# Half of the z projection moved into the normalisation, and the order of the masks, the scan's steps and the time-step chain changed

**Trace summary.** How to read it: one execution, slowest core, us unless ns; L and a number is a source line. 1 busy time by engine, 2 the same in 40 slices (tenths; PEclk the granted TensorE clock), 3 DMA queues, 4 the chain that set the end, 5 groups by cost and what they waited for, 6 DMA issues and landing times.

```text
span 1439.7 us, 22875 instructions; the slowest of 8 cores (1423.5 to 1439.7 us)
## 1 busy us (share of the span) xinstructions
PE 1278.2 (89%) x7236; PEld 521.1 (36%) x7236; DVE 832.2 (58%) x1386; ACT 868.6 (60%) x1081; POOL 110.7 (8%) x187
## 2 busy tenths in 40 slices
PE   2788988888988989989888988897888999999997
PEld 1344444323333323323322333332223444444443
DVE  1576852766766776676686677676652222332257
ACT  5466652777887887878687778687773312211122
POOL 2200000000000001000100000001001000010022
PEclk9999999999999999999999999998879999999999
DMA  9841673311221132131221011015106931153264
GB/s 232 141 81 48 110 146 92 82 36 45 64 51 57 38 62 63 39 76 36 43 67 36 34 61 36 34 61 94 45 4 127 234 57 18 15 74 29 92 219 159
DMA packets 117636, 109.35 MB, mean 76 GB/s; under 512 B 67984, under 2 KB 96016, under 8 KB 117520
## 3 DMA queue, kind: packets, MB, share of 16 engines
q1 hardware_dynamic: 65376, 83.51, 18.6%
q0 software_dynamic: 52144, 24.38, 14.5%
HBM read 103.81 MB, written 28.44 MB: 92 GB/s over the span
## 4 chain that ended last, share of the span: by engine, by line
PE 68%; ACT 12%; DVE 7%; issue 7%; DMA 5%; SPq 0%; DVEq 0%; ACTq 0%; POOL 0%; POOLq 0%
PE ps L311 15%; PE ps L1032 10%; PE ps L1020 8%; PE ps L1038 7%; ACT spF L1072 6%; PE ps L396 5%; PE ps L1089 4%; PE ps L1253 4%; PE ps L1222 4%; PE ps L1227 4%; PE ps L317 3%; PE ps L377 3%; DMA wst<-w_in 2%; ACT wtb L1072 2%; DMA xmore<-x 1%
## 5 line engine op out<-in xcount | busy, mean ns | idle before, releaser
L1072 ACT ACTIVATE wtb<-ps 128x1024 bf16<-128x1024 f32 (+2 forms) x320 | 284.8, 895 | 109.0 <-PE ps L1020 78.0
L311 PE MATMUL ps<-hT,wst 128*128 128x512 bf16 x1152 | 263.2, 383 | 14.5 <-DMA yn_feat<-ynst 4.4
L1020 PE MATMUL ps<-qT,kT 64*128 64x512 bf16 (+3 forms) x1280 | 213.1, 365 | 32.6 <-ACT spD L1072 12.4
L1072 ACT ACTIVATE spF<-ps 128x1024 bf16<-128x1024 f32 x192 | 185.7, 1026 | 37.9 <-PE ps L1020 36.4
L311 PEld LDWEIGHTS ps<-hT,wst 128*128 128x128 bf16 x1152 | 112.9, 99 | 153.0 <-issue 23.5
L396 PE MATMUL ps<-hT,wst 128*128 128x512 bf16 x512 | 161.3, 393 | 4.8 <-DVE ynst L944 4.6
L1236 ACT ACTIVATE gs<-ps,bgate 128x512 f32<-128x512 f32 x64 | 44.0, 687 | 172.1 <-PE ps L311 139.8
L1038 PE MATMUL ps<-Ssum,cb 128*128 128x512 bf16 (+2 forms) x512 | 143.3, 362 | 0.0
L1239 DVE TENSOR_TENSOR tt<-ps,gs 128x512 f32<-128x512 f32 x64 | 44.3, 692 | 157.1 <-ACT gs L1236 157.1
L1057 DVE TENSOR_TENSOR Ssum<-Ssum,spF 128x1024 bf16<-128x1024 bf16 x168 | 115.7, 689 | 14.6 <-DVE Ssum L1057 9.8
L1020 PEld LDWEIGHTS ps<-qT,kT 64*128 64x128 bf16 x1280 | 53.9, 94 | 192.1 <-issue 185.9
(11 more groups left out here) (123 smaller groups left out, 1566.8 us busy)
## 6 DMA issues: line engine op xcount, KB each, us to landing
seg<-cs_rows SPq DMA_DIRECT2D x32, 512.0 KB, 3.7
wst<-w_in POOLq DMA_DIRECT2D x32, 256.0 KB, 5.4
wst<-w_in POOLq DMA_DIRECT2D x5, 1024.0 KB, 13.0
region<-x SPq DMA_DIRECT2D x8, 512.0 KB, 13.6
xmore<-x SPq DMA_DIRECT2D x8, 512.0 KB, 14.0
sz_rows<-zst SPq DMA_DIRECT2D x16, 256.0 KB, 2.8
xs_rows<-xst SPq DMA_DIRECT2D x16, 256.0 KB, 3.3
xsc<-xs_rows SPq DMA_DIRECT2D x16, 256.0 KB, 3.0
```

The lines of the kernel that those rows point to most:

```text
L311: K.op("pe", lambda e, c=c: e.matmul(ps[bank][:], lhsT=wt[:, c, coff:coff + 128], rhs=hT[:, c, g * 512:(g + 1) * 512], start=(c == 0), sto ...
L1020: K.op("pe", lambda e, a_=a_, pr=pr: e.matmul(ps[b0 + a_][:, q0:512], lhsT=kT[par][pr, c * 128:(c + 1) * 128], rhs=qT[par][pr, qs:qs + nq] ...
L1072: K.op("act", lambda e: e.activation(out=dst, in_=psall[:, b0:b0 + 2, q0:512], func=fn), r=[B_ps[b0], B_ps[b0 + 1]], w=[bd])
```

**Timings so far.**

- time, median of 3 runs (lowest to highest): 1444.27 us (1443.46 to 1447.68)
- the profiled execution: 1441.25 us
- span of its slowest core (all cores): 1439.7 us (1423.5 to 1439.7)
- TensorE (PE) busy: 1278.2 us, 89% of the span
- ScalarE (ACT) busy: 868.6 us, 60%
- VectorE (DVE) busy: 832.2 us, 58%
- GpSimd (POOL) busy: 110.7 us, 8%
- chain that ended last, by engine: PE 68%, ACT 12%, DVE 7%, issue 7%, DMA 5%

**Computes.**

```python
h = rmsnorm(x, norm_pre)
z_ssd, xbc, dt_raw, q, k, v, z_sb, gates = split(h @ w_in)     # 1024 + 1536 + 16 + 4 * 1024 + 2048 columns
xbc = silu(causal_conv4(xbc) + conv_b)                          # per channel, 4 taps
xs, bm, cm = split(xbc)                                         # 1024, 256, 256
dt = softplus(dt_raw + dt_bias); a = -exp(a_log)
y = ssd_scan(xs, dt, a, bm, cm, d_skip)                         # chunked scan
y = gated_group_rmsnorm(y, z_ssd, ssd_norm, groups=2)           # y * silu(z_ssd), then RMS norm per group
o = stick_breaking(q, k, v)                                     # causal attention, log-space cumulative sums
g = sigmoid(gates + b_gate)
merged = g[:, :1024] * (y @ w_ssd_proj) + g[:, 1024:] * ((o * silu(z_sb)) @ w_sb_proj)
return x + rmsnorm(merged @ w_out, norm_post)
```

**Change tried.** Normalisation and z: half 0 of the z weights is loaded ahead of the first block of convolution weights. From tile 5 on, z units of half 0 are projected while x is normalised, two for each of the tiles 5 to 8 and one for each later tile; the nine convolution projections follow from tile 10 on, two or one for each tile. A unit's SiLU and store are emitted one tile later, ahead of the tile's eviction. z is stored by half tiles from four buffers of 512 columns, where two of 1024 columns stood. The convolution stage keeps the 16 units of half 1, fewer for each block.

Time-step chain: its VectorE part is split off and emitted one block later, the two steps that follow are one block later each, and two copies go from VectorE to ScalarE.

Loop: the mask of a diagonal block is emitted one group later in the second phase and two groups later in the first one, instead of right after the block's softplus or exp. The scan's second-phase list has 10 entries for 14; the two steps on the decay rows (sub, lim) of the next chunk stand in the first phase now, and the last eviction of a chunk at the head of the next chunk's list. The background projections get other budgets.

```diff
@@ -453,7 +453,7 @@
     cs_dr = nc.dram_tensor("cs_rows", [256, 128], F32).ap()
     B_csd = Buf()
     sz_dr = nc.dram_tensor("sz_rows", [L, 1024], BF16).ap()
-    B_szd = [Buf() for _ in range(NT)]
+    B_szd = [[Buf(), Buf()] for _ in range(NT)]
     xs_dr = nc.dram_tensor("xs_rows", [L, 1024], BF16).ap()
     B_xsd = [[Buf(), Buf()] for _ in range(8)]
     bt_dr = nc.dram_tensor("bt_rows", [L, 256], BF16).ap()
@@ -483,8 +483,10 @@
     B_acc = [Buf(), Buf()]
     xcT = [sb("xcT%d" % i, [128, L], BF16) for i in range(2)]
     B_xcT = [Buf(), Buf()]
-    zst = [sb("zst%d" % i, [128, 1024], BF16) for i in range(2)]
-    B_zst = [[Buf(), Buf()] for _ in range(2)]
+    zst = [sb("zst%d" % i, [128, 512], BF16) for i in range(4)]
+    B_zst = [Buf() for _ in range(4)]
+    zn = [0]
+    zlate = []
     xst = [sb("xst%d" % i, [128, 8, 128], BF16) for i in range(4)]
     B_xst = [Buf() for _ in range(4)]
 
@@ -530,15 +532,23 @@
         proj_feat(wt, bw, (cbk % 4) * 128, g, bank)
         copy_op(eng, xraw[xi][:, 3 + g * 512:3 + (g + 1) * 512], ps[bank][:], [B_ps[bank]], [B_xraw[xi][g]])
 
-    def z_unit(u):
-        t, hf = u // 2, u % 2
-        bank = 6 + hf
+    def z_mm(t, hf):
+        k_ = zn[0] % 4
+        bank = 6 + zn[0] % 2
+        zn[0] += 1
         proj_tok(wz, [B_wz[hf]], hf * 512, 512, t, ps[bank][:], bank)
-        zs, bz = zst[t % 2], B_zst[t % 2]
-        K.op("act", lambda e: e.activation(out=zs[:, hf * 512:(hf + 1) * 512], in_=ps[bank][:], func=AF.Silu),
-             r=[B_ps[bank]], w=[bz[hf]])
-        if hf == 1:
-            K.dma("sp", sz_dr[t * 128:(t + 1) * 128, :], zs[:], r=bz, w=[B_szd[t]])
+        zlate.append((t, hf, k_, bank))
+
+    def z_out():
+        while zlate:
+            t, hf, k_, bank = zlate.pop(0)
+            K.op("act", lambda e, k_=k_, bank=bank: e.activation(out=zst[k_][:], in_=ps[bank][:], func=AF.Silu),
+                 r=[B_ps[bank]], w=[B_zst[k_]])
+            K.dma("sp", sz_dr[t * 128:(t + 1) * 128, hf * 512:(hf + 1) * 512], zst[k_][:], r=[B_zst[k_]], w=[B_szd[t][hf]])
+
+    def z_unit(t, hf):
+        z_mm(t, hf)
+        z_out()
 
     def ident(cbk):
         xr, a_ = xraw[cbk % 3], acc[cbk % 2]
@@ -604,6 +614,8 @@
              r=[B_dts], w=[B_dts])
         K.op("act", lambda e: e.activation(out=dts[:, 3, :, :], in_=dts[:, 2, :, :], func=AF.Ln, bias=1.0, scale=1.0),
              r=[B_dts], w=[B_dts])
+
+    def dt_soft2():
         K.op("dve", lambda e: e.tensor_scalar(out=aneg, in0=aneg, scalar1=-1.0, scalar2=None, op0=ALU.mult),
              r=[B_aneg], w=[B_aneg])
         K.op("dve", lambda e: e.scalar_tensor_tensor(out=dts[:, 4, :, :].rearrange("p t h -> p (t h)"),
@@ -627,8 +639,7 @@
              r=[B_ps[6]], w=[B_exa])
         K.op("act", lambda e: e.activation(out=exa[:, 2, :, :].rearrange("p t h -> p (t h)"), in_=ps[7][:, 0:256], func=AF.Exp),
              r=[B_ps[7]], w=[B_exa])
-        K.op("dve", lambda e: e.tensor_copy(out=dts[:, 0, :, :].rearrange("p t h -> p (t h)"), in_=ps[6][:, 0:256]),
-             r=[B_ps[6]], w=[B_cs, B_dts])
+        copy_op("act", dts[:, 0, :, :].rearrange("p t h -> p (t h)"), ps[6][:, 0:256], [B_ps[6]], [B_cs, B_dts])
 
     def dt_rows():
         K.op("dve", lambda e: e.tensor_tensor(out=dkeep[:, 0, :, :], in0=dts[:, 0, :, :], in1=dts[:, 1, :, :], op=ALU.subtract),
@@ -639,8 +650,7 @@
             K.op("pe", lambda e, k_=k_: e.transpose(
                 out=ps[6][:, k_ * 128:(k_ + 1) * 128], in_=dts[:, 0, k_ * 8:(k_ + 1) * 8, :].rearrange("p t h -> p (t h)"),
                 identity=CF(CI_ID)), r=[B_cs, B_cf], w=[B_ps[6]])
-        K.op("dve", lambda e: e.tensor_copy(out=csT, in_=ps[6][:, 0:256].rearrange("p (k l) -> p k l", k=2)),
-             r=[B_ps[6]], w=[B_csT] + B_xbuf)
+        copy_op("act", csT, ps[6][:, 0:256].rearrange("p (k l) -> p k l", k=2), [B_ps[6]], [B_csT] + B_xbuf)
         K.dma("sp", cs_dr.rearrange("(k p) l -> p k l", k=2), csT, r=[B_csT], w=[B_csd])
 
     K.op("pool", lambda e: e.memset(mhalf[:], -0.5), w=[B_mhalf])
@@ -654,11 +664,14 @@
     K.dma("sp", convb[:], convb_d, w=[B_convb])
     for t in range(4, NXB):
         a_load(t)
+    K.dma("pool", wz[:, :, 0:512], w_in_v[:, :, 0:512], w=[B_wz[0]])
     xw_blk[0] = load_w([(C_XBC, 512)])
     for i in range(3):
         K.op("pool", lambda e, i=i: e.memset(xraw[i][:, 0:3], 0.0), w=[B_xraw[i][4]])
     a_stats(0)
     a_stats(1)
+    zt = list(range(NT))
+    first9 = [(b, g) for g in range(3) for b in range(3)]
     for t in range(-1, NT):
         if 0 <= t + 2 < NT and t >= 0:
             a_stats(t + 2)
@@ -666,33 +679,40 @@
             a_apply(t + 1)
             if t + 1 + NXB < NT:
                 a_load(t + 1 + NXB)
+        z_out()
         if t >= 0:
             a_evac(t)
         if t == 11:
             K.dma("pool", wz[:, :, 1024:1040], w_in_v[:, :, C_DT:C_DT + 16], r=[B_hT[8]], w=[B_wz[2]])
             xw_blk[1] = load_w([(C_XBC + 512, 512)])
-            for hf in range(2):
-                K.dma("pool", wz[:, :, hf * 512:(hf + 1) * 512], w_in_v[:, :, hf * 512:(hf + 1) * 512], w=[B_wz[hf]])
-        if t >= 4 and t % 4 < 3:
-            proj_g(t % 4, t // 4 - 1, "dve")
+            K.dma("pool", wz[:, :, 512:1024], w_in_v[:, :, 512:1024], w=[B_wz[1]])
+        for _ in range(2 if 5 <= t < 9 else 1 if t >= 9 else 0):
+            z_mm(zt.pop(0), 0)
+        for _ in range(2 if 10 <= t < 13 else 1 if t >= 13 else 0):
+            proj_g(*first9.pop(0), "dve")
+    z_out()
     K.dma("sp", hv[:], hv_d, w=[B_hv])
     K.dma("sp", cf[:], cst_d, w=[B_cf])
     K.dma("sp", bgate[:], bgate_d, w=[B_bgate])
     for cbk in range(3):
         proj_g(cbk, 3, "dve" if cbk == 0 else "act")
+        if cbk == 0:
+            z_unit(zt.pop(0), 0)
     if upto == "A":
         return finish([dump_bf("hT", hT[:], [128, 8, L], B_hT)])
 
-    zq = list(range(32))
+    zq = [(t, 1) for t in range(NT)]
 
     def z_units(n):
         for _ in range(n):
             if zq:
-                z_unit(zq.pop(0))
+                z_unit(*zq.pop(0))
 
     ident(0)
     for i in range(12):
         taps(i)
+        if i == 3:
+            dt_soft2()
         if i + 1 < 12:
             ident(i + 1)
         nb = i + 2
@@ -705,18 +725,17 @@
             trans(i - 1)
             trans_evac(i - 1)
         if 3 <= nb < 12:
-            z_units(1)
             proj_g(nb, 2, "act")
             proj_g(nb, 3, "act")
             z_units(1)
         if i == 0:
             dt_proj()
-            z_units(2)
+            z_units(1)
         elif i == 2:
             dt_soft()
-        elif i == 3:
+        elif i == 4:
             dt_cum()
-        elif i == 4:
+        elif i == 5:
             dt_rows()
         elif i == 7:
             item_load(0)
@@ -725,7 +744,7 @@
             if i == 10:
                 item_load(2)
                 item_load(3)
-            z_units(6)
+            z_units(3)
         silu(i)
     need(("qk", 0, 0))
     need(("v", 0, 8))
@@ -791,10 +810,12 @@
         K.dma("sp", xsc[k_][:], xs_dr[rows, :], r=[B_xsd[b][half] for b in range(8)], w=[B_xsc[k_]])
         K.dma("sp", bct[k_][:], bc_dr.rearrange("k p l -> p k l")[:, :, rows], r=B_bcd, w=[B_bct[k_]])
         K.dma("sp", btk[k_][:], bt_dr[rows, :], r=[B_btd[b][half] for b in range(2)], w=[B_btk[k_]])
-        K.dma("sp", sz[k_][:], sz_dr[rows, :], r=[B_szd[c]], w=[B_sz[k_]])
+        K.dma("sp", sz[k_][:], sz_dr[rows, :], r=B_szd[c], w=[B_sz[k_]])
 
     def heads(ap):
         return ap.rearrange("p (h d) -> p h d", h=8)
+
+    ev_of = {}
 
     def ssd_lists(c):
         k_ = c % 2
@@ -953,15 +974,17 @@
             if c + 1 < NT:
                 load_seg(c + 1)
 
-        pre_ = [[(sub, 0)], [(sub, 1)], [(lim, 0), (lim, 1)]]
+        pre_ = [[(sub, 0)], [(sub, 1)], [(lim, 0)], [(lim, 1)]]
         sp_ = [[(scores,)], [(mscf,)], [(yoff, 0)], [(yoffm, 0)], [(yoff, 1), (xwf,)], [(yoffm, 1)], [(yinit, 0)],
-               [(state, 0)], [(statea, 0)], [(state, 1), (yinit, 1)], [(statea, 1)], [(yadd, 0)], [(yadd, 1)], [(nextload,)]]
-        ex_ = [[], [(expo, 0)], [(expo, 1), (attn, 0)], [(attn, 1), (nextseg,)], [(diag, 0), (prevb, 0)], [(diaga, 0)],
-               [(diag, 1), (prevb, 1)], [(diaga, 1), (gate, 0)], [(gate, 1), (sq, 0)], [(sq, 1)], [(norm, 0), (norm, 1)], [],
-               [(tr,)], [(ev,)]]
+               [(state, 0)], [(statea, 0)], [(state, 1), (yinit, 1)], [(statea, 1)], [(yadd, 0)], [(yadd, 1), (nextload,)]]
         if c == 0:
             sp_ = [[], [], []] + pre_ + sp_
-        return pre_, sp_, ex_
+        else:
+            sp_ = [[(ev_of[c - 1],)]] + sp_ + pre_
+        ex_ = [[], [(expo, 0)], [(expo, 1), (attn, 0)], [(attn, 1), (diag, 0)], [(diaga, 0), (diag, 1)], [(diaga, 1), (gate, 0), (nextseg,)],
+               [(sq, 0), (gate, 1), (prevb, 0)], [(sq, 1), (prevb, 1)], [(norm, 0), (norm, 1)], [(tr,)]]
+        ev_of[c] = ev
+        return sp_, ex_
 
     def run_micro(m):
         pe0 = K.cnt["pe"]
@@ -1071,7 +1094,11 @@
```

(24 more changed lines are left out.)

**Effect.** The kernel now needs 2.8% less time.

The changed kernel takes 1404.54 us (median) beside 1445.63 us for the kernel before, run beside it: a ratio of 0.9715, 95% interval 0.9693 to 0.9736, some 41 us faster. The forecast was 1421 us, with a range of 1404 to 1438.

The account below looks back on a forecast made before the run. The prediction priced both places by TensorE's time, idle in the normalisation and busy 650.49 us of 730 in the loop. About 13 us from the front and 10 us from the loop gave 1421 us, range 1404 to 1438.

Parts of the forecast that it names:

- TensorE waits for VectorE in small pieces: Loop: TensorE, busy 650.49 us of 730, waits for VectorE in small pieces, as the 10.7 us for gn; 10 us counted on.
- most of VectorE's waiting costs TensorE nothing: Loop: most of VectorE's waiting, with 78.5 and 66.7 us before the masks, costs TensorE nothing; gain taken as 10 us.
- Late masks let sums and evictions pass: Loop: masks emitted later let sums and evictions pass on VectorE; part of the 10 us, no size of its own.
- The denser scan steps fit the ten groups of a second phase.: Loop, second phases: the denser scan steps fit the ten groups; part of the 10 us, no size of its own.
- The moved background projections might starve ScalarE in the loop: Loop: part of the strongest way to a slower kernel, with the loop ending near 1452 us; slower was given 0.08.
- The normalisation grows by some 18 us: Front, normalisation: 27.7 us of z units enter, about 9.8 us of idle TensorE takes them in, so it grows some 18 us.
- The convolution stage loses 27.7 us of z and a 6.5 us wait for a store, and gives 3 us back: Front, convolution blocks: 16 z units (27.7 us) and a 6.53 us store wait go; 3 us taken off because VectorE is busy.
- The block of 9.5 us: Front, convolution stage: a block without its second z unit needs about 9.5 us of TensorE, where a block took 11.25.
- The front's sum: Front, normalisation and convolution blocks together: -27.7 - 6.5 + 18 + 3, about -13 us.

**Why the forecast had the direction and the range right, and its sum wrong.**

The forecast said 1421 us, from 13 us to be gained in the front (normalisation and convolution blocks) and 10 us in the loop. Measured were 1404.54 us: the front gave nothing, the loop about 44 us on the slowest core of the kernel before and 40 us by the median of the 8 cores. Two errors of opposite sign kept the time at the edge of the range, half a microsecond inside it; that the range held is luck.

**The main cause.** In the kernel before, the last steps of a scan chunk (norm, transposes, eviction) ran over into the head of the next first phase (logits and softplus), where they stood on VectorE behind masks that wait for ScalarE and beside the decay steps of the next chunk; TensorE, in order, held back the logits for them, and ScalarE, which sets the pace of a first phase, sat idle: 76.6 us in the 16 first phases, 23.0 us after the change. The new scan lists alone, in an otherwise old kernel, do the norm and the transposes in the second phase, the decay steps late in the first one and the eviction as the first step of its head; they give the whole gain: ratio 0.9697 (0.9665 to 0.9729), first phases 313.8 us in all for 365.7, ScalarE idle 27.4 us. Which of the moved steps weighs most was not isolated. Emitting the masks later, alone in the old kernel, leaves the steps there but lets them pass, and gives most of it: 0.9766 (0.9719 to 0.9812), ScalarE idle 38.0 us. The new budgets of the background projections alone give 0.9902 (0.9874 to 0.9930), with ScalarE idle 68.9 us. Lists and late masks cure the same stall, so their gains don't add: taking either out of the changed kernel leaves ratios of 0.9750 and 0.9700, beside 0.9715 with both.

**TensorE waits for VectorE in small pieces, "most of VectorE's waiting costs TensorE nothing", 10 us (loop).** The place was right, the size was the step that failed. The forecast priced the stall by what TensorE waits, as the 10.7 us for the scan's norm (gn). The price is ScalarE's: a first phase needs about 18 us of ScalarE and took 21.6 to 24.1 us in the middle of the loop. One stall is paid three times over: by the transposes' wait for gn, by a background projection's wait for the bank that the late eviction holds (1.61 us in a phase from the middle of the loop), and in some phases by TensorE's clock, which stood at 0.50 for 6.82 us behind 3.08 us in which TensorE was busy 1.78 us. After the change a middle first phase takes 18.8 to 19.3 us at a granted clock of 1.00. The 57.0 us of the first phases were to be had by asking what ends ScalarE's waits in a first phase, not what TensorE waits for over the loop. The Trainium skill says in "Perfetto Trace Analysis", under "Tensor Engine Instruction (MATMUL, LD_WEIGHTS)", that ScalarE, VectorE and GpSimd are strict FIFOs; the trace agrees, since gn starts only once the mask ahead of it has waited 1.40 us for ScalarE, and where the masks come later it starts 0.29 us behind the head of the phase instead of 2.00.

**"Late masks let sums and evictions pass" (loop).** This happened: VectorE's waits ahead of the masks fell from 78.5 and 66.7 us to 14.6 and 13.2. Beside the new lists it is not a gain. TensorE now waits 12.0 us for masks of the second phase (behind its exp), and with the masks put back to their old place in the changed kernel the second phases are 14.7 us shorter, the first ones 10.2 us longer, and the kernel takes 0.9700 of before. In the four pairs of kernels whose loops differ by the late masks alone the second phases are 6.9 to 15.1 us longer with them, and TensorE waits 6.8 to 12.0 us for them; that this wait is the cause of the longer second phases fits in size and was not isolated.

**"The denser scan steps fit the ten groups of a second phase."** Right but for one step, the eviction, which opens the next first phase; it was the heart of the matter, and the forecast gave it no number of its own.

**The moved background projections might starve ScalarE in the loop (part of the way to a slower kernel).** This did not come. The new budgets alone give 0.9902, and with the old budgets in the changed kernel the second phases are 9.5 us longer in all; two of them, where projections of the next heads have to be made up, take 36.2 us each.

**The normalisation grows by some 18 us: 27.7 us of z, less 9.8 us of idle TensorE that takes part of it in (front).** This is the step of the front that failed. The stage grew by 25.8 us: the first convolution block starts at 96.99 us instead of 71.16. TensorE's busy time up to there rose by 28.1 us, close to the forecast's 27.7, but its idle time fell by 2.3 us only (36.65 to 34.39) and not by 9.8. Most of that idle time, 23.1 us before and 25.7 after, lies ahead of the end of the chain's wait for x, while x and the first weights were still under way. Two things were left out. The z weights are loaded ahead, beside x, and the wait for x on the chain ends at 31.2 us instead of 26.5; no run moved the z weights alone, so that they are the cause is argued. The Trainium skill ("DMA: Bandwidth & Descriptors", "Queues, rings and completion order") says that each DMA engine takes turns between the queues that have work; this 4.7 us delay agrees with it, though no run here shows the turns. And the half-tile stores of z meet the same traffic: one of them landed 11.49 us after its issue and kept its buffer, and TensorE waited 2.56 us behind it.

**The convolution stage loses 27.7 us of z and a 6.5 us wait for a store, and gives 3 us back (front).** From the first block to the first q projection it took 148.5 us before and 121.9 us after: 26.6 us less, for 31 forecast. The 6.5 us were mis-read: 6.53 us is that store's way from issue to landing as the chain shows it, and TensorE waited 1.27 us for the buffer. The block of 9.5 us was right (184.06 to 193.59 us on the chain). But work that used to overlap the first block's taps was done already: TensorE is busy only 18.70 us of the 23 from 97 to 120 us, at a clock of 0.85, where it was busy 20.54 us of the 23 from 71.16 us before, at 1.00.

**The front's sum.** 25.8 - 26.6 + 1.3 (from the first q projection to the first logits) is +0.6 us on core 4 before rounding, where -13 was forecast. With the whole front put back to the old one and the new loop kept the kernel took 1394.24 us, 0.9675 (0.9651 to 0.9699) of before, beside 0.9715 (0.9693 to 0.9736) of the whole change; over the 8 cores the loop's first ScalarE step starts at 243.3 us (median) before, at 245.5 us after the change and at 242.9 us with the old front. The front is worth nothing, and perhaps costs a few us. The failed term is the normalisation's idle TensorE: to fill it one needs the data there, and most of that idle time lies before the data were there.

**What to carry to other kernels.**

Where one engine's list of small steps is laid beside the groups of a stage, count entries against groups: what runs over lands at the head of the next stage, in the in-order queues ahead of the work that sets its pace. For each stage ask which engine has the most busy time and what ends its waits; a 1 us stall of another engine may be paid by the busiest one, and again by the clock. A piece of DMA on the chain is its whole way from issue to landing: before it is counted as a gain, read in the timeline how long an engine waited for it. Two cures of one stall don't add, so test each alone before keeping both: here the late masks, beside the new lists, bring 10.2 us in the first phases and cost 14.7 us in the second ones.

**What the runs showed of the hardware that was not expected.**

TensorE's granted clock fell without a long pause. In the 3.08 us from 403.30 us of the kernel before (core 4), at a clock of 1.00, TensorE was busy 1.78 us and its single waits were 1.00 us or less; in the next 6.82 us it was busy 6.33 us at a clock of 0.50, the 1.2 GHz level. In another first phase with 5.01 us busy of 8.00 and a wait of 1.61 us the clock stayed at 1.00. Before, five of the thirteen middle first phases had a mean clock of 0.93 or less; after, none.

A store of 128 KB, of a kind that landed in 4.1 us by the median on core 4, landed 11.49 us after its issue where the DMA engines were also loading x and weights (share 0.80 from 36 to 52 us, core 4). ScalarE waited 3.40 us for its buffer, and TensorE 2.56 us behind ScalarE.
